# Two attention steps' scores issued as a pair behind each odd step's turned probabilities, in two of four branches

## The chip, the cores and the metric

The kernel runs on one core of a Trainium2 chip. Its time is the device time of that core in microseconds (us), and the median of several runs is taken. The engines of the core run their own instruction lists in order and meet at semaphores: TensorE (PE: matmuls, with its weight loads as PEld), VectorE (DVE), ScalarE (ACT), GpSimd (POOL) and SyncE (SP), which issues the transfers.

## What is computed

Two layers of a transformer block on 256 latent and 256 context tokens, 1024 channels wide, all in float32. Each layer is a half-step feed-forward, four attention branches side by side, merged by gates, and another half-step feed-forward:

```python
for l in range(DEPTH):                       # DEPTH = 2
    h = ffn_sublayer(h, ...)                 # latent and context tokens
    y_a = differential attention             # branch A
    y_b = neighbourhood attention + context  # branch B, 8 heads, a bias on latent keys
    y_c = grouped-query attention            # branch C, 8 query heads, 2 key heads, q and k normed
    y_d = sliding-window attention + sink    # branch D
    acc = sum_i sigmoid(u @ gate_i) * (y_i @ w_branch_i)
    h = h + mod * rms_norm(acc @ w_out)
    h = ffn_sublayer(h, ...)
```

In the second layer only the latent tokens are carried on, so queries and gates have 256 columns there and 512 in the first.

## The kernel before

**Products.** A weight tile ("unit") is 128 x 1024 float32. ACT rounds it to a high half (`split_high`, L321), DVE makes the rest as a low half (`split_low`, L327), two units ahead of use. TensorE then multiplies it in two parts: "high w" is 16 matmuls with the high half (L338 and L339 in turn), "low w" is 8 with the low half (L347). The low part ends the accumulation, and ACT empties the PSUM bank into `gate` or `proj` (`window_taken`, L1228 and L1230).

**A branch.** A `Branch` runs J attention steps, 16 in the first layer and 8 in the second. A step j is two heads (s = 0, 1) of 128 queries. In the first layer steps 0, 1, 4, 5, 8, 9, 12, 13 see 512 keys and the others 256; in the second layer all see 512. The stations of a step are:

- `scores(j)` on PE (L1155): two matmuls, each on 64 of the 128 rows of the array, into PSUM banks 0 and 1 for even j, 6 and 7 for odd j. It waits until the exponentials of step j-2 are done, since they read those banks.
- `row_max(j)` on DVE: in branch B a bias is added first for the steps with latent keys (L1454), then the row maximum (L1464) and its scaling (L1475).
- `exps(j)` on ACT (L1304, two, one for each head).
- `scale_probs(j)` on DVE: reciprocal (L1496) and two scalings (L1499).
- `flip(j)` on PE (L1165): transposes of the probabilities, which `keep_probs(j)` on ACT (L1314) copies out.
- `mix(p)` on PE (L1180), once for two steps: probabilities times values, followed by `high_of_out` (ACT, L1327) and `low_of_out` (DVE, L1505).

**Work between the steps.** Each branch also computes its gates (8 units) and the next branch's projections (6 units in B and in C). Those that are left when the steps begin (w from 3 up in both branches of the first layer, from 5 in B and from 6 in C of the second) are cut into their high and low parts and dealt out by `points`: point 0 before the steps, points 1+2j and 2+2j inside step j, a last one behind them. In these branches they all go to PSUM bank 5, so high w waits until ACT has emptied low w-1:

```python
banks = 1 if self.deep and w > self.ahead else 2
if w >= banks:
    pe.wait_ge(self.taken.sem, self.taken.at(w - banks + 1))
```

The points of branches B and C in the first layer are, as "step: point 1+2j / point 2+2j": 0: low 3 / high 4; 1: none / low 4; 2: high 5 / none; 3: low 5 / none; 4: high 6 / low 6; 5: none / high 7; 6: low 7 / none; 7: high 8 / none; 8: low 8 / high 9; 9: low 9 / none; 10: high 10 / none; 11: low 10 / none; 12: high 11 / low 11; 13: high 12 / none; 14: low 12 / none; 15: high 13 / none. In branch B of the second layer each odd step j = 1, 3, 5 has a low part before its flip and "high w, low w" (w = 7, 9, 11) at point 2+2j; each even step has only a high part, at point 2+2j. In branch C of the second layer they are: 0: low 6 / high 7; 1: low 7 / high 8; 2: low 8 / none; 3: high 9 / low 9; 4: high 10 / low 10; 5: high 11 / low 11; 6: high 12 / none; 7: low 12 / high 13.

The order on each engine is written out by hand in `tensor`, `scalar` and `vector`, and nothing reorders it.

Of the kernel before, what the change touches and what calls it, by code (L numbers as in the profile page):

```python
# [171 lines left out]
def past(k):  # L172

    return not isinstance(k, int) or k > 0
# [8 lines left out]
def build(nc, tokens, small, cond, weights, mods, na_rows, h_kept, c_kept, out, stop=None):  # L183
# [3 lines left out]
    with ExitStack() as ctx:  # L187
# [733 lines left out]
        class Branch(Stage):  # L921
# [4 lines left out]
            def __init__(self, layer, index, T, norm, before):  # L926
                self.l, self.index, self.b, self.T, self.norm, self.before = layer, index, BRANCHES[index], T, norm, before
                b = self.b
# [2 lines left out]

                self.deep = b != "A"
                self.early = 2 if self.deep else 1

                self.roped, self.normed = b != "B", b == "C"

# [9 lines left out]
                J = self.J = len(self.steps)  # L946
# [169 lines left out]
            def tensor(self, pe):  # L1116
                b, T, J, NP = self.b, self.T, self.J, self.NP
# [29 lines left out]
                def scores(j):  # L1147
                    t, q, key, nkeys = self.steps[j]
                    kt = t if self.nk == BT else 0
                    pe.wait_ge(self.part_made.sem, self.part_made.at(self.nk + t + 1))  # L1150
                    if past(j + 1 - self.early):
                        pe.wait_ge(self.expd.sem, self.expd.at(j + 1 - self.early))
                    for s in range(2):
                        rows = slice(s * HD, (s + 1) * HD)
                        m = pe.matmul(ps[:, self.score_bank(j) + s, 0:nkeys], q_all[rows, t, q:q + P], k_all[rows, kt, key:key + nkeys], start=True, stop=True)  # L1155
                    m.then_inc(self.scored.sem, 1)

                def flip(j):
                    nkeys = self.steps[j][3]
                    pe.wait_ge(self.probs.sem, self.probs.at(j + 1))  # L1160
                    if past(j):
                        pe.wait_ge(self.pt_made.sem, self.pt_made.at(j))
                    for s in range(1 if b == "A" else 2):
                        for c in range(nkeys // P):
                            m = pe.transpose(ps[:, 2 + s, c * P:(c + 1) * P], prob[:, j % 2, s, c * P:(c + 1) * P], ident)  # L1165
                    m.then_inc(self.flipped.sem, 1)
# [17 lines left out]
                def sub_sum(p):  # L1184

                    pe.wait_ge(self.sub_squared.sem, self.sub_squared.at(p + 1))
                    if p >= 2:
                        pe.wait_ge(self.sub_rstd.sem, self.sub_rstd.at(2 * p - 3))
                    pe.matmul(ps[:, 4 + p % 2, S_X:2 * S_X], ones[:, :], sq[:, p % 2, 0:S_X], start=True, stop=True).then_inc(self.sub_summed.sem, 1)
# [2 lines left out]
                    scores(j)  # L1192
                self.window_parts(pe, 0)
                for j in range(J):
                    if j + self.early < J:
                        scores(j + self.early)
                    self.window_parts(pe, 1 + 2 * j)
                    if b == "A" and j % 2 and j >= 3:
                        sub_sum((j - 3) // 2)
                    if j % 2 == 0 and j:  # L1200
                        mix(j // 2 - 1)
                    flip(j)
                    self.window_parts(pe, 2 + 2 * j)
                mix(NP - 1)
                for at, (w, part) in enumerate(self.points[2 * J + 1]):
# [55 lines left out]
            def scalar(self, act):  # L1261
                b, T, J, NP = self.b, self.T, self.J, self.NP
# [54 lines left out]
                def high_of_out(p):  # L1317
                    t, q, _, _ = self.steps[2 * p]
                    bank = 4 + p % 2
                    act.wait_ge(self.mixed.sem, self.mixed.at(p + 1))  # L1320
                    if b == "A":
                        act.activation(o_a[:, t, q:q + S_X], ps[:, bank, 0:S_X], ACT.Copy).then_inc(self.o_high.sem, 1)
                        if p >= 2:
                            act.wait_ge(self.sub_summed.sem, self.sub_summed.at(p - 1))
                        act.activation(sq[:, p % 2, 0:S_X], ps[:, bank, 0:S_X], ACT.Square).then_inc(self.sub_squared.sem, 1)
                        return
                    act.activation(q_high[:, t, q:q + S_X], self.out_of(p), ACT.Copy).then_inc(self.o_high.sem, 1)  # L1327
# [18 lines left out]
                exps(0)  # L1346
                self.window_results(act, 0)
                for j in range(J):
                    if j + 1 < J:
                        exps(j + 1)  # L1350
                    self.window_results(act, 1 + 2 * j)
                    keep_probs(j)
                    if j % 2 == 0 and j:
                        high_of_out(j // 2 - 1)
                    if b == "A":
                        for p in self.subs(j):
                            sub_root(p)
                        for p in self.subs(j - 1):
                            sub_high(p)
                    self.window_results(act, 2 + 2 * j)  # L1360
                high_of_out(NP - 1)
                if b != "A":
                    self.window_results(act, 2 * J + 1)
# [59 lines left out]
            def vector(self, dve):  # L1423
                b, T, J, NP = self.b, self.T, self.J, self.NP
# [21 lines left out]
                def row_max(j):  # L1446
                    t, q, key, nkeys = self.steps[j]
                    f = sum(step[2] == 0 for step in self.steps[:j])
                    both = ps[:, self.score_bank(j):self.score_bank(j) + 2]
                    dve.wait_ge(self.scored.sem, self.scored.at(j + 1))  # L1450
                    if b == "B" and key == 0:
                        n = self.l * 8 + f
                        dve.wait_ge(bias_landed[f % NA_SLOTS].sem, 16 * (n // NA_SLOTS + 1))
                        dve.scalar_tensor_tensor(out=both[:, :, 0:S_X], in0=na_bias[:, f % NA_SLOTS], scalar=1.0 / SCALE,  # L1454
                                                 in1=both[:, :, 0:S_X], op0=ALU.mult, op1=ALU.add).then_inc(self.masked.sem, 1)
                        dve.wait_ge(self.masked.sem, self.masked.at(f + 1))
                    if b == "D" and key == 0:
                        a = P - q
                        m = smv("mask", pattern="p (i s k) -> p i s k", i=2, s=2)[:, q // P]
                        dve.tensor_tensor(both[:, :, a:a + P], both[:, :, a:a + P], m, ALU.add).then_inc(self.masked.sem, 1)  # L1460
                        dve.wait_ge(self.masked.sem, self.masked.at(f + 1))
                    if past(j - 1):
                        dve.wait_ge(self.probs.sem, self.probs.at(j - 1))
                    dve.tensor_reduce(stat[:, j % 2, 0], both[:, :, 0:nkeys], AX.X, ALU.max).then_inc(self.maxed.sem, 1)  # L1464
                    dve.wait_ge(self.maxed.sem, self.maxed.at(j + 1))
                    if b == "D":
                        sink = smv("sink", self.l, DEPTH, "p (t s) -> p t s", s=2)[:, t]

                        dve.scalar_tensor_tensor(out=stat[:, j % 2, 5], in0=stat[:, j % 2, 0], scalar=SCALE, in1=sink,
                                                 op0=ALU.mult, op1=ALU.max).then_inc(self.capped.sem, 1)  # L1470
                        dve.wait_ge(self.capped.sem, self.capped.at(j + 1))
                        dve.tensor_tensor(stat[:, j % 2, 3], sink, stat[:, j % 2, 5], ALU.subtract).then_inc(self.sunk.sem, 1)
                        dve.tensor_scalar(stat[:, j % 2, 1], stat[:, j % 2, 5], -1.0, None, ALU.mult).then_inc(self.shifted.sem, 1)
                    else:
                        dve.tensor_scalar(stat[:, j % 2, 1], stat[:, j % 2, 0], -SCALE, None, ALU.mult).then_inc(self.shifted.sem, 1)  # L1475
# [46 lines left out]
                self.window_splits(dve, split_low, 0)  # L1522
                scale_probs(0)
                for j in range(J):
                    if j + self.early < J:
                        row_max(j + self.early)
                    self.window_splits(dve, split_low, 1 + 2 * j)
                    if j + 1 < J:
                        scale_probs(j + 1)
                    if b == "A":  # L1530
                        for p in self.subs(j - 1):
                            sub_scale(p)
                        for p in self.subs(j - 2):
                            sub_low(p)
                    elif j % 2 == 0 and j:
                        low_of_out(j // 2 - 1)
                    self.window_splits(dve, split_low, 2 + 2 * j)
                if b != "A":
                    low_of_out(NP - 1)
                    self.window_splits(dve, split_low, 2 * J + 1)  # L1540
                    return
# [343 lines left out]
```

## Time and profile before

| | |
|---|---|
| median of 3 runs | 2532.7 us (2530.32 to 2536.41) |
| span of the profiled execution | 2530.5 us |
| PE busy | 2428.9 us, 96% |
| DVE busy | 1581.3 us, 62% |
| ACT busy | 1064.8 us, 42% |

No time of its own stands beside the profiled execution's span; the span is 0.2 us from the fastest run and 2.2 us below the median, so the two are read as the same scale. In the timelines one row is one instruction or several alike ("x8"), with its start, its length, and in brackets the time for which its engine had been idle. Matmuls overlap, so on PE the distance from one start to the next start is what a piece of work takes, not the length in its row.

### The profile page before, as it was taken

The numbers are of one execution on the slowest core, as the hardware profiler recorded it, in microseconds if no ns is written. First come the engines' busy times: TensorE is split into PE (matmuls) and PEld (weight loads), VectorE is DVE, ScalarE is ACT, GpSimd is POOL, SyncE is SP. The second block draws the span as 40 slices with busy tenths as digits, with TensorE's granted clock in tenths as the row PEclk, the third lists the DMA queues.
The fourth block names the chain that finished last, engine by engine and source line by source line (L and its number), as shares of the span: only waits on it lengthen the run. The fifth ranks groups of instructions, "written<-read, shape, count | busy, mean of one in ns | idle before, by whom it ended". The sixth has DMA issues, their size and how long they took to land.

```text
span 2530.5 us, 31850 instructions
## 1 busy us (share of the span) xinstructions
PE 2428.9 (96%) x12584; PEld 1973.4 (78%) x12584; DVE 1581.3 (62%) x2620; ACT 1064.8 (42%) x1842; POOL 27.4 (1%) x43
## 2 busy tenths in 40 slices
PE   6999998999999999989999989999989999988998
PEld 3888886877767676768888868888868788778998
DVE  2798888355455557688887874333355456588654
ACT  5222235355454535462222342222354555556444
POOL 0000000000000000000000000000000000000000
PEclk9999999999999999999999999999999999999999
DMA  5556554321322112225655523322234243233554
GB/s 234 184 207 216 187 178 159 95 76 63 104 71 71 63 67 84 71 88 192 210 206 191 186 99 108 100 99 85 96 113 141 76 142 121 88 125 126 185 178 154
DMA packets 98069, 331.42 MB, mean 131 GB/s; under 512 B 11009, under 2 KB 12033, under 8 KB 97281
## 3 DMA queue, kind: packets, MB, share of 16 engines
q1 hardware_dynamic: 97922, 329.39, 38.4%
q8 instruction: 100, 1.64, 0.3%
q14 instruction: 47, 0.39, 0.0%
HBM read 323.06 MB, written 6.29 MB: 130 GB/s over the span
## 4 chain that ended last, share of the span: by engine, by line
PE 90%; DVE 4%; ACT 3%; issue 1%; DMA 1%; SPq 0%; POOL 0%; DVEq 0%; ACTq 0%
PE ps L347 26%; PE ps L338 24%; PE ps L339 24%; PE ps L649 5%; PE ps L1180 3%; PE ps L1155 3%; PE ps L1165 3%; DVE w_low L327 1%; ACT w_high L321 1%; ACT prob L1304 0%; PE ps L548 0%; DMA mod_first<-in_mods 0%; DVE stat L1464 0%; PE ps L1124 0%; ACT pt L1314 0%
## 5 line engine op out<-in xcount | busy, mean ns | idle before, releaser
L327 DVE TENSOR_TENSOR w_low<-raw,w_high 128x1024 fp32r<-128x1024 f32 (+1 forms) x488 | 551.7, 1136 | 495.3 <-ACT w_high L321 494.5
L321 ACT ACTIVATE w_high<-raw 128x1024 fp32r<-128x1024 f32 (+1 forms) x488 | 481.6, 990 | 762.1 <-DMA raw<-in_weights 761.9
L338 PE MATMUL ps<-u_high,w_high 128*128 128x512 f32 (+1 forms) x2208 | 771.0, 361 | 4.2 <-DVE acc L1421 1.4
L339 PE MATMUL ps<-u_low,w_high 128*128 128x512 f32 (+1 forms) x2208 | 762.6, 357 | 0.0
L347 PE MATMUL ps<-u_high,w_low 128*128 128x512 f32 (+1 forms) x2496 | 542.9, 362 | 4.8 <-DVE w_low L327 4.8
L347 PEld LDWEIGHTS ps<-u_high,w_low 128*128 128x128 f32 x2496 | 422.5, 190 | 91.6 <-issue 19.7
L338 PEld LDWEIGHTS ps<-u_high,w_high 128*128 128x128 f32 x2208 | 418.8, 190 | 89.4 <-issue 17.1
L339 PEld LDWEIGHTS ps<-u_low,w_high 128*128 128x128 f32 x2208 | 418.9, 190 | 58.1
L410 DVE CUSTOM_DVE_ANT_0 ps<-mod_raw,c_all,smalls 128x1024 f32<-128x1024 f32 x256 | 319.5, 1290 | 2.2 <-DMA mod_raw<-in_mods 1.7
L338 PE MATMUL ps<-hid_high,w_high 128*128 128x512 f32 (+1 forms) x704 | 249.0, 362 | 0.0
L339 PE MATMUL ps<-hid_low,w_high 128*128 128x512 f32 (+1 forms) x704 | 249.0, 362 | 0.0
L347 PE MATMUL ps<-hid_high,w_low 128*128 128x512 f32 (+1 forms) x704 | 161.6, 362 | 0.0
L338 PEld LDWEIGHTS ps<-hid_high,w_high 128*128 128x128 f32 x704 | 132.9, 189 | 20.6
L339 PEld LDWEIGHTS ps<-hid_low,w_high 128*128 128x128 f32 x704 | 132.9, 189 | 20.6
L1304 ACT ACTIVATE prob<-ps,stat 128x512 f32<-128x512 f32 (+1 forms) x192 | 116.5, 616 | 54.3 <-DVE stat L1475 54.3
L347 PEld LDWEIGHTS ps<-hid_high,w_low 128*128 128x128 f32 x704 | 122.5, 189 | 20.6
L1314 ACT ACTIVATE pt<-ps 128x1024 f32<-128x1024 f32 (+2 forms) x96 | 76.3, 795 | 145.0 <-PE ps L1165 144.7
L1464 DVE TENSOR_REDUCE stat<-ps 128x2 f32<-128x1024 f32 (+1 forms) x96 | 100.4, 1046 | 45.2 <-PE ps L1155 43.1
L649 PE MATMUL ps<-u_high,w_high 128*128 128x512 f32 (+1 forms) x288 | 89.7, 398 | 37.6 <-ACT u_high L586 37.6
L743 DVE TENSOR_TENSOR hid<-silu_g,ps 128x512 f32<-128x512 f32 (+1 forms) x88 | 54.4, 618 | 98.5 <-PE ps L347 98.2
L1155 PE MATMUL ps<-k_all,q_all 64*128 64x512 f32 (+1 forms) x384 | 93.7, 570 | 6.6 <-ACT prob L1304 6.4
L649 PEld LDWEIGHTS ps<-u_high,w_high 128*128 128x128 f32 x288 | 56.5, 205 | 51.3 <-issue 41.3
(151 smaller groups left out, 2258.5 us busy)
## 6 DMA issues: line engine op xcount, KB each, us to landing
raw<-in_weights SPq DMA_DIRECT2D x360, 512.0 KB, 3.5
mod_raw<-in_mods SPq DMA_DIRECT2D x128, 512.0 KB, 4.2
raw<-in_weights SPq DMA_DIRECT2D x64, 384.0 KB, 3.1
raw<-in_weights SPq DMA_DIRECT2D x64, 320.0 KB, 2.9
mod_first<-in_mods SPq DMA_DIRECT2D x16, 512.0 KB, 13.1
h_kept<-h SPq DMA_DIRECT2D x16, 256.0 KB, 2.0
na_bias<-in_na_rows SPq DMA_DIRECT2D x16, 256.0 KB, 4.0
h<-h_kept SPq DMA_DIRECT2D x2, 2048.0 KB, 8.0
```

The source lines that it names most:

```text
L321: act.activation(w_high[s][:, 0:width], raw[s][:, 0:width], ACT.Copy).then_inc(high_made.sem, 1)
L327: dve.tensor_tensor(w_low[s][:, 0:width], raw[s][:, 0:width], w_high[s][:, 0:width], ALU.subtract).then_inc(low_made.sem, 1)
L338: pe.matmul(o, w_high[s][:, w], x_high(x), start=first and a == 0, stop=False)
L339: pe.matmul(o, w_high[s][:, w], x_low(x), start=False, stop=False)
L347: done = pe.matmul(o, w_low[s][:, w], x_high(x), start=False, stop=last and a == len(terms) - 1)
L410: done = dve.tensor_tensor_reduce(out=ps[:, 4 + 2 * s:6 + 2 * s].rearrange("p a b -> p (a b)"), in0=mod_raw[i % MOD_SLOTS][:, :], in1=c_al ...
L649: pe.matmul(ps[:, banks[e], 0:W], w_high[SLOT_OF[self.n0 + e]][:, k], x[:, k, 0:W], start=k == 0 and x is u_high, stop=False)
L1155: m = pe.matmul(ps[:, self.score_bank(j) + s, 0:nkeys], q_all[rows, t, q:q + P], k_all[rows, kt, key:key + nkeys], start=True, stop=True)
L1165: m = pe.transpose(ps[:, 2 + s, c * P:(c + 1) * P], prob[:, j % 2, s, c * P:(c + 1) * P], ident)
L1304: e = act.activation(prob[:, j % 2, s, 0:nkeys], ps[:, self.score_bank(j) + s, 0:nkeys], ACT.Exp, bias=stat[:, j % 2, 1, s:s + 1], scale=S ...
L1314: act.activation(pt[:, j // 2 % 2, 0:ns, 0:nkeys // P, half], ps[:, 2:2 + ns, 0:nkeys].rearrange("p s (c q) -> p s c q", q=P), ACT.Copy).t ...
L1464: dve.tensor_reduce(stat[:, j % 2, 0], both[:, :, 0:nkeys], AX.X, ALU.max).then_inc(self.maxed.sem, 1)
```

## The change

In branches B and C the scores are no longer issued one step at a time at the head of each iteration. The first two are issued ahead as before; after that, each odd step j issues `scores(j + 1)` and `scores(j + 2)` together, right behind its flip. DVE takes the two row maxima together there. ACT and DVE do `exps(j + 1)` and `scale_probs(j + 1)` of an odd step at the end of the iteration, behind the work of point 2+2j; those of an even step stay where they were. Branches A and D are as before.

```diff
@@ Branch.__init__
                 self.early = 2 if self.deep else 1
+                self.paired = b in "BC"
@@ Branch.tensor
                 for j in range(J):
-                    if j + self.early < J:
+                    if j + self.early < J and not self.paired:
                         scores(j + self.early)
                     self.window_parts(pe, 1 + 2 * j)
...
                     flip(j)
+                    if self.paired and j % 2 and j + 1 < J:
+                        scores(j + 1)
+                        scores(j + 2)
                     self.window_parts(pe, 2 + 2 * j)
@@ Branch.scalar
                 for j in range(J):
-                    if j + 1 < J:
+                    if j + 1 < J and not (self.paired and j % 2):
                         exps(j + 1)
                     self.window_results(act, 1 + 2 * j)
                     keep_probs(j)
...
                     self.window_results(act, 2 + 2 * j)
+                    if j + 1 < J and self.paired and j % 2:
+                        exps(j + 1)
@@ Branch.vector
                 for j in range(J):
-                    if j + self.early < J:
+                    if j + self.early < J and not self.paired:
                         row_max(j + self.early)
                     self.window_splits(dve, split_low, 1 + 2 * j)
-                    if j + 1 < J:
+                    if self.paired and j % 2 and j + 1 < J:
+                        row_max(j + 1)
+                        row_max(j + 2)
+                    if j + 1 < J and not (self.paired and j % 2):
                         scale_probs(j + 1)
...
                     self.window_splits(dve, split_low, 2 + 2 * j)
+                    if j + 1 < J and self.paired and j % 2:
+                        scale_probs(j + 1)
```

On PE in branch B of the first layer, around low 4 and high 5 (`w_low_53` is low 4, `w_high_58` is high 5; L1155 are scores, L1165 transposes; a row without "x" is one matmul). Before:

```order
L339 MATMUL ps<-u_low,w_high_57 128x512
L1155 MATMUL ps<-k_all,q_all 128x256 x2
L1165 MATMUL ps<-smalls,prob 128x128 x8
L347 MATMUL ps<-u_high,w_low_53 128x512 x8
L1155 MATMUL ps<-k_all,q_all 128x512 x2
L338 MATMUL ps<-u_high,w_high_58 128x512
```

and in the changed kernel, where every line number below the edit is greater by 1 here:

```order
L339 MATMUL ps<-u_low,w_high_57 128x512
L1166 MATMUL ps<-smalls,prob 128x128 x8
L1156 MATMUL ps<-k_all,q_all 128x256 x4
L347 MATMUL ps<-u_high,w_low_53 128x512 x8
L338 MATMUL ps<-u_high,w_high_58 128x512
```

The scores of step 3 have moved behind the flip of step 1, to those of step 2, and the scores of step 4 have gone from between low 4 and high 5, which now touch.

On DVE in branch B of the first layer, around steps 8 and 9 (L1454 bias, L1464 maximum, L1475 its scaling, L1496 reciprocal, L1499 scaling of probabilities). Before:

```order
L1454 SCALAR_TENSOR_TENSOR ps<-na_bias,ps 128x2x256
L1464 TENSOR_REDUCE stat<-ps 128x2
L1475 TENSOR_SCALAR stat<-stat 128x2
L327 TENSOR_TENSOR w_low_53<-raw_49,w_high_57 128x1024
L1496 RECIPROCAL stat<-stat 128x2
L1499 TENSOR_SCALAR prob<-prob,stat 128x256 x2
L1505 TENSOR_TENSOR q_low<-ps,q_high 128x256
L1454 SCALAR_TENSOR_TENSOR ps<-na_bias,ps 128x2x256
L1464 TENSOR_REDUCE stat<-ps 128x2
L1475 TENSOR_SCALAR stat<-stat 128x2
L1496 RECIPROCAL stat<-stat 128x2
L1499 TENSOR_SCALAR prob<-prob,stat 128x512 x2
```

and changed:

```order
L1460 SCALAR_TENSOR_TENSOR ps<-na_bias,ps 128x2x256
L1470 TENSOR_REDUCE stat<-ps 128x2
L1481 TENSOR_SCALAR stat<-stat 128x2
L1460 SCALAR_TENSOR_TENSOR ps<-na_bias,ps 128x2x256
L1470 TENSOR_REDUCE stat<-ps 128x2
L1481 TENSOR_SCALAR stat<-stat 128x2
L1502 RECIPROCAL stat<-stat 128x2
L1505 TENSOR_SCALAR prob<-prob,stat 128x512 x2
```

Both maxima, with their biases, now stand ahead of the scaling of step 8; before, the maximum of step 8 had a step's other work between it and that scaling.

On ACT in branch B of the second layer, around step 2 (L321 high halves, L1228 the bank of a low part emptied into `gate`, L1304 exponentials, L1314 turned probabilities copied). Before:

```order
L321 ACTIVATE w_high_59<-raw_51 128x1024
L1304 ACTIVATE prob,stat<-ps,stat 128x512 x2
L1228 ACTIVATE gate<-ps 128x256
L1314 ACTIVATE pt<-ps 128x8x128
L321 ACTIVATE w_high_60<-raw_52 128x1024
L1228 ACTIVATE gate<-ps 128x256
L1304 ACTIVATE prob,stat<-ps,stat 128x512 x2
```

and changed:

```order
L321 ACTIVATE w_high_59<-raw_51 128x1024
L1232 ACTIVATE gate<-ps 128x256
L1318 ACTIVATE pt<-ps 128x8x128
L321 ACTIVATE w_high_60<-raw_52 128x1024
L1232 ACTIVATE gate<-ps 128x256
L1308 ACTIVATE prob,stat<-ps,stat 128x512 x4
```

The exponentials of step 2 (the first x2 before) have moved behind two emptied gates and one copy, and are now followed at once by those of step 3.

## Rows read from the trace of the kernel before

Groups 2 and 8 have these columns: stretch and its length, then busy time and number of instructions of PE, PEld, DVE, ACT and POOL, the granted TensorE clock, the share of DMA and GB/s.

**Rows 1.** The page: busy time of the engines, two groups of instructions.

```profile
PE 2428.9 (96%) x12584; PEld 1973.4 (78%) x12584; DVE 1581.3 (62%) x2620; ACT 1064.8 (42%) x1842; POOL 27.4 (1%) x43
...
L327 DVE TENSOR_TENSOR w_low<-raw,w_high 128x1024 fp32r<-128x1024 f32 (+1 forms) x488 | 551.7, 1136 | 495.3 <-ACT w_high L321 494.5
L321 ACT ACTIVATE w_high<-raw 128x1024 fp32r<-128x1024 f32 (+1 forms) x488 | 481.6, 990 | 762.1 <-DMA raw<-in_weights 761.9
```

**Rows 2.** Busy time by stretch: branch B of the first layer.

```profile
680.00:790.00 110.00, 108.57 (x557) 75.53 (x555) 55.68 (x110) 54.85 (x121) 0.00 (x0) 1.00 0.21 68
```

**Rows 3.** Timeline of PE, branch B of the first layer.

```profile
680.70 1.99 PE L1155 MATMUL ps<-k_all,q_all 64*128 64x512 f32 x8
682.62 0.50 PE L338 MATMUL ps<-u_high,w_high 128*128 128x512 f32 x1
...
697.28 1.13 PE L1155 MATMUL ps<-k_all,q_all 64*128 64x512 f32 x4
698.34 0.50 PE L338 MATMUL ps<-u_high,w_high 128*128 128x512 f32 x1
698.68 0.39 PE L339 MATMUL ps<-u_low,w_high 128*128 128x512 f32 x1
...
702.19 1.95 PE L1180 MATMUL ps<-pt,v_all 128*64 128x256 f32 x16
704.07 0.66 PE L1165 MATMUL ps<-smalls,prob 128*128 128x128 f32 x4
...
728.53 0.50 PE L338 MATMUL ps<-u_high,w_high 128*128 128x512 f32 x1
...
732.30 0.60 PE L1165 MATMUL ps<-smalls,prob 128*128 128x128 f32 x4
```

**Rows 4.** Timeline of ACT and PE where a bank is emptied.

```profile
697.39 0.60 ACT L1228 ACTIVATE gate<-ps 128x512 f32<-128x512 f32 x1 [0.81 <-PE ps L347]
...
2192.09 0.38 ACT L1230 ACTIVATE proj<-ps 128x256 f32<-128x256 f32 x1
...
2192.53 0.50 PE L338 MATMUL ps<-u_high,w_high 128*128 128x512 f32 x1 [0.47 <-ACT proj L1230]
```

**Rows 5.** Timeline of DVE and ACT behind the first two scores, same branch.

```profile
681.88 0.70 DVE L1454 SCALAR_TENSOR_TENSOR ps<-na_bias,ps 128x512 f32<-128x512 f32 x1 [3.18 <-PE ps L1155]
...
683.95 0.69 DVE L1454 SCALAR_TENSOR_TENSOR ps<-na_bias,ps 128x512 f32<-128x512 f32 x1
684.07 0.69 ACT L1304 ACTIVATE prob<-ps,stat 128x512 f32<-128x512 f32 x1 [1.63 <-DVE stat L1475]
...
685.93 0.17 DVE L1475 TENSOR_SCALAR stat<-stat 128x2 f32<-128x2 f32 x1
...
687.64 0.16 DVE L1496 RECIPROCAL stat<-stat 128x2 f32<-128x2 f32 x1
687.84 0.88 DVE L1499 TENSOR_SCALAR prob<-prob,stat 128x512 f32<-128x512 f32 x2
```

**Rows 6.** Timeline of ACT, branch B of the second layer.

```profile
2078.15 0.38 ACT L1228 ACTIVATE gate<-ps 128x256 f32<-128x256 f32 x1 [0.89 <-PE ps L347]
2078.43 0.68 ACT L1304 ACTIVATE prob<-ps,stat 128x512 f32<-128x512 f32 x1
...
2079.66 0.21 ACT L1304 ACTIVATION_READ_ACCUMULATOR prob<-ps,stat 128x1 f32 x1
```

**Rows 7.** Timeline of PE: first flips of B and C, second layer.

```profile
2067.63 1.29 PE L1165 MATMUL ps<-smalls,prob 128*128 128x128 f32 x8 [1.96 <-DVE prob L1499]
...
2161.94 0.33 PE L1165 MATMUL ps<-smalls,prob 128*128 128x128 f32 x1 [0.83 <-DVE prob L1499]
```

**Rows 8.** Busy time by stretch around waits of PE, second layer.

```profile
2068.00:2072.00 4.00, 4.00 (x23) 3.95 (x21) 3.58 (x7) 3.04 (x5) 0.00 (x0) 0.57 0.02 6
2145.00:2148.00 3.00, 0.48 (x4) 0.34 (x3) 2.98 (x8) 2.50 (x5) 0.00 (x0) 1.00 0.31 123
2148.00:2150.00 2.00, 2.00 (x19) 2.00 (x18) 1.45 (x3) 1.68 (x4) 0.88 (x1) 1.00 0.13 27
```

## The prediction, made before the changed kernel was run

> **What bounds the kernel now.** I read the page first: PE is busy for 2428.9 of 2530.5 us, DVE and ACT for 62% and 42% [rows 1]. Then the stretch of the first layer in which branch B runs its steps: PE is busy for 108.57 of 110.00 us there [rows 2]. So in the first layer nothing that DVE or ACT does in B and C is waited for; the stretch ends when PE has worked through its list. The change takes no matmul away. It can gain only what PE loses at the seams between pieces of different kinds, and it can lose wherever PE reaches a piece before its input or its bank is ready. For both I went to the timelines, where the distance between starts says what a piece costs.
>
> **What a seam costs.** A lone `scores` of 512 keys takes 1.06 us (697.28 to 698.34), two in a row 1.92 us (680.70 to 682.62) [rows 3]: side by side they save 2 x 1.06 - 1.92 = 0.20 us. The piece ahead of scores or of a mix pays as well: a high part takes 3.85 us ahead of a mix (698.34 to 702.19) and 3.77 us ahead of a flip (728.53 to 732.30), 0.08 us apart [rows 3]; I take the same for scores, which like the mix use half of the array each. The piece behind pays too: the first matmul of a product has 0.50 us where its neighbour has 0.39, 0.11 us [rows 3]. One seam less saves 0.20 + 0.08 + 0.11 = 0.39 us. After the change there are 7 pairs behind the first one in each first-layer branch, 3 in each second-layer branch, 20 in all. Two of these pairs are special (below); the other 18 save 18 x 0.39 = 7.0 us. All of it is PE time, so in the first layer it shortens the end directly.
>
> **What the moved scores covered: the bank.** Before, the scores of step 4 stood between low 4 and high 5. High 5 needs bank 5, which ACT empties only after low 4. Behind a low part's end ACT begins after 0.11 us (697.28, where the next PE piece starts, to 697.39) and takes 0.60 us for 512 columns or 0.38 for 256; PE goes on 0.06 us after ACT's end (2192.09 + 0.38 to 2192.53) [rows 3, 4]. With the 0.11 us of a first matmul that is 0.88 us for 512 columns and 0.66 for 256. Before, 1.06 us of scores hid it; now they are gone and the two parts touch. This happens at low 4/high 5 and low 11/high 12 in B and in C of the first layer: 4 x 0.88 = 3.5 us. In C of the second layer it happens at low 9/high 10, 0.66 us, and at low 10/high 11, where ACT must first finish the copy and the high half of step 4's pair, about 0.3 us more: 0.95 us. Together 5.1 us. The bounds are nothing, and 6 x 1.06 = 6.4 us if each place loses as much as the scores covered.
>
> The Trainium skill ("Perfetto Trace Analysis", Optimizing Tensor Performance, Matmuls) says that independent matmul groups should go round several PSUM banks so that emptying one overlaps the next group. Here all of them use bank 5, and only the work between them did the overlapping. By that rule the change is a step back at exactly these six places; the trace agrees with it in the wait of 0.47 us for ACT at 2192.53 [rows 4].
>
> **What the moved scores covered: the probabilities.** Between a pair's end and the next even flip DVE takes two maxima and then scales. Behind the first pair of branch B (PE is done at 682.62) DVE is through with both maxima at 685.93 + 0.17 = 686.10, 3.48 us later; reciprocal and scaling take 687.64 to 688.72, 1.08 us [rows 3, 5]. So the flip can begin 4.6 us behind the pair. I went through the points of the first layer and laid PE's pieces against that (high 3.85, mix of 512 keys 1.88 from 702.19 to 704.07, of 256 keys half of that, low half of a high part):
> - flip 8: only low 8 and a short mix, 3.0 us, against 4.6: PE waits 1.6 us in B. In C there is no bias (0.70 us for each maximum less), the flip can begin after 3.2 us, and PE waits 0.2 us.
> - flips 4 and 12: high 6 or 11 and a short mix, 4.8 us: just covered. Flips 2, 6, 10 and 14 have short steps and more than 3.8 us: covered.
> - flip 5 in B: `exps(5)` starts at 3.5 us and takes 1.44 [rows 5, 6], the high half 0.99, the low half 1.14 [rows 1], which DVE's list has ahead of step 5's scaling, then 1.08: 8.2 us. PE is there after 4.8 + 0.85 + 1.95 = 7.6: 0.6 us.
> - flip 0 in B: the scores of step 2 no longer stand ahead of it. PE arrives 3.77 + 1.83 us after 682.62, at 688.2, and the probabilities are ready at 688.77: 0.55 us.
>
> Together 3.0 us. If the cover at flips 4 and 12 fails too, a few tenths each are added.
>
> **What ACT's new order costs.** In branch B of the second layer the odd steps 1, 3 and 5 have high w and low w at point 2+2j. ACT now empties low w before `exps(j + 1)`, so the exponentials wait for PE's low part. From its end: 0.11 us, the emptying to 2078.43 (0.28), two exponentials to 2079.87 (1.44), reciprocal and scaling 1.08, and about 0.1 us for two hand-overs [rows 4 to 6]: 3.0 us. PE has only the mix of 1.88 us to do. It waits 1.1 us at flips 2, 4 and 6, 3.4 us in all. In the other places a low part at 2+2j is followed by a high part and this is hidden: in C of the second layer, for example, step 3's low 9 is followed by high 10 and a mix.
>
> **The start of the second layer's branches.** PE already waits for the first probabilities, 1.96 us in B and 0.83 in C [rows 7]. The scores of step 2 stood ahead of that flip, so their 1.06 us were free, and the flip's start is set by DVE and stays where it is. Now they are paid behind flip 1: the special pair costs 1.92 - 1.06 = 0.86 us in each branch, 1.7 us.
>
> **The clock.** Behind B's wait the granted clock is 0.57 for 4 us, the lower of its two levels (1.2 GHz) for most of it, and behind a stretch in which PE worked 0.48 of 3.00 us it stays at 1.00 [rows 8]. C's wait grows from 0.83 to about 1.9 us, as long as B's. 4.00 us at 0.57 do what 2.3 us do at the full clock, so such a fall costs 1.7 us. I count half of that, 0.8 us, since one row speaks for it and one against. The Trainium skill ("TensorE: Matmul & The Clock Gate", What's actually happening) says that the slow clock is the default and that activity releases it, so waits are what to look for; which of the two rows C will follow it does not decide here.
>
> **The sum.** -7.0 + 5.1 + 3.0 + 3.4 + 1.7 + 0.8 = +7.0 us. Against the profiled span of 2530.5 us that is 2537.5. The median of the runs is 2.2 us above that span, so the median of the changed kernel is forecast at 2532.7 + 7.0 = 2539.7 us, slower by 0.28%.
>
> **Rivals.**
> - The waits are half as long as I laid them out: hand-overs overlap, PE arrives later than my sums say. The 13.2 us of losses become 6.6 and the sum is 0: 2533. For it speaks that each wait is a difference of two sums of several microseconds; against it that each piece has its own row.
> - Faster: the seams. If a seam is worth more than 0.39 us, since its three parts may not be all, and ACT empties banks behind work that I did not see, 20 x 0.39 = 7.8 us come through with at most 3 us of waits: about 2528. It decides from the point where the six bank places cost nothing. The row at 2192.53 shows such a wait, so I give it little.
> - The clock: besides C's first flip there are new waits of 1.1 to 1.6 us in front of four flips. If each is followed by the low level, 5 x 1.7 = 8.5 us are counted instead of 0.8: about 2547. Against it: behind C's 0.83 us the clock did not fall, and B's fell behind more than these.
>
> **How the numbers follow.** Forecast 60% (2536 to 2543), half-size waits 21%, clock 13%, faster 6%. A measurement of this kernel tells about 0.2%, 5 us, from no change. The forecast case is beyond +5 us in four fifths of its range, the clock case always, the half-size case hardly: slower 0.63, same 0.31, faster 0.06. For the range I leave out the faster case and the upper half of the clock case: 2532.5 to 2546.
>
> **What the changed profile would show.** Pairs of scores at 1.92 us behind odd flips (or 1.06 for 256 keys); PE idle before high 5 and high 12 for the emptied bank; idle before flip 8 of B in the first layer, about 1.6 us, and none to speak of in C; three waits of about 1.1 us before flips 2, 4, 6 of B in the second layer; the first flips of both second-layer branches at the same distance from their scores as before. Wrong would be: no wait at high 5; B's second-layer span not longer by about 4 us; a clock below 1.00 in the first layer's branches; or a change outside B and C of more than 1 us.

## The result, and the profile after

The changed kernel takes 2539.58 us (median of 9 runs, 2538.95 to 2541.24) against 2532.5 us before (9 runs): ratio 1.0028, 95% interval 1.002 to 1.0037. It is slower by 0.28%, as forecast (2539.7 us).

On the page of the changed kernel the engines' busy times have hardly moved; the span has.

```profile
span 2539.5 us, 31850 instructions
PE 2425.3 (96%) x12584; PEld 1976.6 (78%) x12584; DVE 1581.6 (62%) x2620; ACT 1066.7 (42%) x1842; POOL 27.4 (1%) x43
```

Against [rows 1], PE is busy for 3.6 us less in a span that is 9.0 us longer: work has become cheaper and waits have come in. Next, the waits of PE, grouped by what ended them (time in total, times, the longest):

```profile
PE ps L1166 <- DVE prob L1505: 13.1, 10, 3.0
...
PE ps L338 <- ACT proj L1234: 3.0, 5, 0.7
...
PE ps L338 <- ACT gate L1232: 2.7, 4, 0.7
```

Before, the same three groups had 4.8, 0.5 and 1.3 us. The flips now wait 13.1 us for scaled probabilities and the high parts 5.7 us for ACT to empty a bank. Those are the two kinds of place that the forecast named.

To see where each microsecond went I cut four stretches, one for each branch that the change touches, from the start of its first scores to the start of the next branch's first transposes. Busy time and clock in these four stretches of the changed kernel (columns as in groups 2 and 8 of the rows ahead):

```profile
681.51:785.21 103.70, 98.72 (x522) 70.36 (x521) 53.11 (x107) 52.47 (x113) 0.00 (x0) 1.00 0.19 67
828.32:929.61 101.29, 98.25 (x522) 70.51 (x521) 48.24 (x100) 52.66 (x114) 0.00 (x0) 1.00 0.17 58
2060.88:2124.73 63.85, 56.78 (x377) 44.59 (x377) 37.14 (x62) 33.20 (x64) 0.00 (x0) 0.97 0.26 91
2159.98:2217.64 57.66, 53.03 (x354) 40.25 (x353) 31.04 (x53) 31.77 (x62) 0.00 (x0) 1.00 0.21 75
```

In every one PE is busy for less time than before (100.48, 100.48, 57.18, 53.73) and idle for more. Length of the stretch, before and after, beside what the terms of the forecast give for it:

| stretch | before | after | difference | forecast |
|---|---|---|---|---|
| B, first layer | 101.91 | 103.70 | +1.79 | +1.8 |
| C, first layer | 101.91 | 101.29 | -0.62 | -0.8 |
| B, second layer | 59.82 | 63.85 | +4.03 | +3.5 |
| C, second layer | 55.85 | 57.66 | +1.81 | +1.7, and 0.8 for the clock |

Together +7.0 us. The other 2.0 us of the difference between the two spans lie outside the four stretches, where both kernels have the same instructions: +0.8 ahead of B's first scores, -0.7 between C of the first layer and B of the second, +1.8 behind the last stretch. A part of it is the clock in branch D, which the change does not touch. From its first scores to its last, D of the first layer takes 64.01 us instead of 65.62: its first flip waits for 1.89 us (before 1.90), but the granted clock of the 4 us behind is 1.00 (before 0.57). D of the second layer takes 33.08 us instead of 32.25: it waits for 3.28 us (before 3.29), and the clock behind is 0.50 (before 0.62). So 0.8 of the last 1.8 us are the clock's, and the cause of the other 1 us stays open. From kernel to kernel below the first scores of B start anywhere from 679.9 to 681.5 us although nothing ahead of them differs, so differences of 1 to 2 us between two spans come without any edit. Lengths of stretches in which the clock does not fall repeat far better: that of branch A, which no kernel changes, is 120.32 to 120.35 us in all of them. The experiments are therefore read by stretches, each from one profiled execution.

Three places in the timeline show the mechanisms; of each only the rows that matter are shown. PE at low 4 and high 5 of B, first layer, with ACT's row between them:

```profile
696.24 2.11 PE L347 MATMUL ps<-u_high,w_low 128*128 128x512 f32 x8
698.38 0.60 ACT L1232 ACTIVATE gate<-ps 128x512 f32<-128x512 f32 x1 [2.08 <-PE ps L347]
699.03 0.50 PE L338 MATMUL ps<-u_high,w_high 128*128 128x512 f32 x1 [0.69 <-ACT gate L1232]
```

From low 4's start to high 5's are 2.79 us, where eight such matmuls take 1.82: 0.97 us for the bank. PE and DVE around the pair of steps 8 and 9 in the same branch:

```profile
732.12 1.99 PE L1156 MATMUL ps<-k_all,q_all 64*128 64x512 f32 x8
734.04 2.11 PE L347 MATMUL ps<-u_high,w_low 128*128 128x512 f32 x8
735.37 0.69 DVE L1460 SCALAR_TENSOR_TENSOR ps<-na_bias,ps 128x512 f32<-128x512 f32 x1
736.10 1.22 DVE L1470 TENSOR_REDUCE stat<-ps 128x2 f32<-128x1024 f32 x1
737.43 0.17 DVE L1502 RECIPROCAL stat<-stat 128x2 f32<-128x2 f32 x1
737.63 0.88 DVE L1505 TENSOR_SCALAR prob<-prob,stat 128x512 f32<-128x512 f32 x2
738.57 1.10 PE L1166 MATMUL ps<-smalls,prob 128*128 128x128 f32 x8 [1.41 <-DVE prob L1505]
```

The pair takes 1.92 us. Step 9's bias and maximum (735.37 to 737.43) run before step 8's scaling, and flip 8 begins 4.5 us behind the pair's end. And PE, ACT and DVE at flip 2 of B, second layer:

```profile
2080.20 1.95 PE L1181 MATMUL ps<-pt,v_all 128*64 128x256 f32 x16
2080.31 0.38 ACT L1232 ACTIVATE gate<-ps 128x256 f32<-128x256 f32 x1 [3.02 <-PE ps L347]
2080.59 0.68 ACT L1308 ACTIVATE prob<-ps,stat 128x512 f32<-128x512 f32 x1
2082.14 0.17 DVE L1502 RECIPROCAL stat<-stat 128x2 f32<-128x2 f32 x1 [0.39 <-ACT prob L1308]
2083.27 1.10 PE L1166 MATMUL ps<-smalls,prob 128*128 128x128 f32 x8 [1.12 <-DVE prob L1505]
```

ACT had been idle for 3.02 us until PE's low part ended at 2080.20; only then came the emptying and the exponentials. From there to the flip are 3.07 us.

### The profile page after: what moved, and what is told of

It is laid out like the page before. It is cut to its first block, busy times and chain, and to the rows that moved or that the text cites. A ratio compares the mean times of both kernels' runs of the same rounds, so it can differ in the third digit from the quotient of the medians.

```text
span 2539.5 us, 31850 instructions
## 1 busy us (share of the span) xinstructions
PE 2425.3 (96%) x12584; PEld 1976.6 (78%) x12584; DVE 1581.6 (62%) x2620; ACT 1066.7 (42%) x1842; POOL 27.4 (1%) x43
## 4 chain that ended last, share of the span: by engine, by line
PE 89%; DVE 4%; ACT 4%; issue 2%; DMA 1%; SPq 0%; POOL 0%; DVEq 0%; ACTq 0%
PE ps L347 26%; PE ps L338 24%; PE ps L339 24%; PE ps L649 5%; PE ps L1156 3%; PE ps L1181 3%; PE ps L1166 3%; ACT prob L1308 1%; DVE w_low L327 1%; DVE stat L1470 1%; ACT w_high L321 1%; DMA mod_first<-in_mods 0%; PE ps L548 0%; PE ps L1125 0%; ACT pt L1318 0%
## 5 line engine op out<-in xcount | busy, mean ns | idle before, releaser
L321 ACT ACTIVATE w_high<-raw 128x1024 fp32r<-128x1024 f32 (+1 forms) x488 | 481.5, 989 | 765.5 <-DMA raw<-in_weights 765.1
## 6 DMA issues: line engine op xcount, KB each, us to landing
mod_first<-in_mods SPq DMA_DIRECT2D x16, 512.0 KB, 13.1
```

The lines of the kernel that those rows point to most:

```text
L321: act.activation(w_high[s][:, 0:width], raw[s][:, 0:width], ACT.Copy).then_inc(high_made.sem, 1)
```

## The experiments

All lengths are those of the four stretches, in the order B and C of the first layer, B and C of the second. The changed kernel has 103.70, 101.29, 63.85, 57.66. Five of the kernels have a single time: ACT's order 2543.61 us, both orders 2535.62, no bias 2537.07, the bank covered 2536.24, DVE's order 2539.88. Beside the first four the kernel before took 2536.61 us, 4 us more than its median above, so single times do not tell these kernels apart.

**ACT's order alone, and both orders.** Which of the two lists held the probabilities back in B of the second layer? First ACT alone goes back to exponentials ahead of the point's work, in branch B:

```diff
@@ Branch.scalar
+                    if j + 1 < J and b == "B" and j % 2:
+                        exps(j + 1)
                     self.window_results(act, 2 + 2 * j)
-                    if j + 1 < J and self.paired and j % 2:
+                    if j + 1 < J and b == "C" and j % 2:
                         exps(j + 1)
```

> Stretches, from a branch's first scores to the next branch's first transposes (before / changed kernel): B and C of the first layer 101.91 / 103.70 and 101.91 / 101.29 us, B and C of the second 59.82 / 63.85 and 55.85 / 57.66 us. Here ACT in branch B does exps(j+1) of an odd step ahead of the work of point 2+2j, DVE as in the changed kernel. My theory: the wait of 1.12 us at flips 2, 4 and 6 of B in the second layer does not go, since DVE scales only behind the low half of the unit at that point, and ACT now makes that unit's high half after the exponentials (2.9 + 1.0 + 1.2 + 1.1 = 6.2 us behind the pair against PE's 4.9): 1.1 to 1.4 us each, stretch 63.8 to 64.7 us. Rival, ACT's order alone made the wait: stretch 60.5 us. The other three stretches stay within 0.3 us of the changed kernel.

Measured: 103.66, 101.29, 63.87, 59.11. The wait is still there, and DVE's rows show why:

```profile
2080.30 0.17 DVE L1483 TENSOR_SCALAR stat<-stat 128x2 f32<-128x2 f32 x1
2080.86 1.23 DVE L327 TENSOR_TENSOR w_low<-raw,w_high 128x1024 fp32r<-128x1024 f32 x1 [0.39 <-ACT w_high L321]
2082.00 0.16 DVE L1504 RECIPROCAL stat<-stat 128x2 f32<-128x2 f32 x1
2082.20 0.88 DVE L1507 TENSOR_SCALAR prob<-prob,stat 128x512 f32<-128x512 f32 x2
```

The low half of the next unit waits for ACT's high half and stands ahead of the reciprocal. The exponentials were early and it helped nothing: the flips wait for 1.14, 1.13 and 1.13 us. (C of the second layer grew by 1.5 us though nothing in it was changed; that is the clock, last section.)

With the same edit on DVE as well (`scale_probs(j + 1)` ahead of `window_splits(2 + 2j)` in B):

> In branch B both ACT and DVE do the even step's exponentials and scaling ahead of the work of point 2+2j. My theory: the scaling ends 4.6 us behind the pair, PE arrives after 4.9, so the three waits of 1.12 us go: B of the second layer 60.5 us instead of 63.85. Rival, something else holds PE there: above 62. B of the first layer: within 0.3 us of 103.70, since its waits hang on the two maxima.

Measured: 103.70, 101.24, 60.26, 57.64. The 3.6 us are back, a little more than 3 x 1.12, and DVE now goes from the second maximum straight to the reciprocal, with the split behind it:

```profile
2079.07 0.17 DVE L1483 TENSOR_SCALAR stat<-stat 128x2 f32<-128x2 f32 x1
2079.15 0.17 DVE L1504 RECIPROCAL stat<-stat 128x2 f32<-128x2 f32 x1
2079.35 0.88 DVE L1507 TENSOR_SCALAR prob<-prob,stat 128x512 f32<-128x512 f32 x2
2080.15 1.22 DVE L327 TENSOR_TENSOR w_low<-raw,w_high 128x1024 fp32r<-128x1024 f32 x1
```

**DVE's order alone**, the fourth corner (DVE's edit without ACT's):

> The missing quarter: in branch B DVE scales ahead of the split of point 2+2j, ACT does the exponentials behind the point's work as in the changed kernel. Theory, the exponentials wait for PE's low part all the same: B of the second layer 63.85 us as in the changed kernel. Rival, DVE's order alone made the wait: 60.3. B of the first layer 103.7.

Measured: 103.70, 101.29, 63.81, 57.64; flips 2, 4 and 6 wait 1.12 us each as before. So there are two chains that each reach the flip about 1.1 us late, one by ACT's wait for PE and one by DVE's wait for the split. Either alone makes the whole wait, and only moving both removes it. My forecast had named the first and not the second.

**Without the bias.** To see whether the waits in B of the first layer come from the two maxima on DVE:

```diff
@@ Branch.vector, row_max
-dve.scalar_tensor_tensor(out=both[:, :, 0:S_X], in0=na_bias[:, f % NA_SLOTS], scalar=1.0 / SCALE,
-                         in1=both[:, :, 0:S_X], op0=ALU.mult, op1=ALU.add).then_inc(self.masked.sem, 1)
+dve.scalar_tensor_tensor(out=both[:, :, 0:2], in0=na_bias[:, f % NA_SLOTS, :, 0:2], scalar=1.0 / SCALE,
+                         in1=both[:, :, 0:2], op0=ALU.mult, op1=ALU.add).then_inc(self.masked.sem, 1)
```

> The bias of branch B is added to 2 columns of each head instead of 256, the rest of the changed kernel is kept: two maxima come about 1.2 us earlier. My theory, the waits at flips 0, 5 and 8 of B in the first layer (0.43 + 0.40 + 1.41 us) come from DVE's two biased maxima: B of the first layer falls to C's 101.3 us. The three waits of 1.12 us in B of the second layer stay, since they hang on PE's low part: 63.1 us (0.7 off at the first flip), or 61.6 if the clock then stays high there. Rival, the waits in the first layer come from ACT's order: B stays above 103.

This kernel leaves out most of the bias, so its result is not the block's; it only shows what the bias costs. Measured: 101.52, 101.29, 63.34, 57.66. B of the first layer falls by 2.2 us to within 0.2 us of C. Flips 0 and 5 no longer wait, and flip 8 waits 0.49 us instead of 1.41 (C, which has no bias, waits 0.29 us there):

```profile
735.64 0.55 PE L1166 MATMUL ps<-smalls,prob 128*128 128x128 f32 x3 [0.49 <-DVE prob L1505]
```

In B of the second layer the three waits of 1.12 us stay, as they must if a low part of PE makes them.

**The bank covered.** Low and high parts are kept apart in B and C of the first layer:

```diff
@@ Branch.__init__, behind the points
+                if self.paired and J == 16:
+                    self.points[28] = self.points[27] + self.points[28]
+                    self.points[27] = []
@@ Branch.tensor
+                    if self.paired and J == 16 and j == 1:
+                        self.window_parts(pe, 4)
                     if self.paired and j % 2 and j + 1 < J:
                         scores(j + 1)
                         scores(j + 2)
-                    self.window_parts(pe, 2 + 2 * j)
+                    if not (self.paired and J == 16 and j == 1):
+                        self.window_parts(pe, 2 + 2 * j)
```

> In B and C of the first layer the pair of steps 2 and 3 stands behind low 4 instead of ahead of it, and high 12 goes from ahead of flip 13 to behind the pair of steps 14 and 15, so that no low part touches the next high part. My theory: each of the four places gives back 0.97 us: C of the first layer 99.4 us, B 101.8 to 102.3 (a new wait of up to 0.5 us at flip 13). Rival, the wait for the bank only moves to the next flip: both stay as they were, 101.3 and 103.7. The second layer is unchanged.

Measured: 102.43, 99.32, 63.87, 59.15 (the last by the clock again). C gives back 1.97 us, twice 0.97. B gives back 1.27, just less than expected, and has a new wait at flip 13:

```profile
695.39 1.13 PE L1159 MATMUL ps<-k_all,q_all 64*128 64x256 f32 x8
696.46 0.50 PE L338 MATMUL ps<-u_high,w_high 128*128 128x512 f32 x1
...
763.40 0.77 PE L1169 MATMUL ps<-smalls,prob 128*128 128x128 f32 x5 [0.41 <-DVE prob L1511]
```

The first two rows are the pair of steps 2 and 3, which now stands between low 4 and high 5: it takes 1.07 us, and high 5 follows without a wait. The new wait costs B more than its bracket: from the start of low 11 to flip 13 are 2.49 us, where a low part between two flips takes 1.94 (753.32 to 755.26 in the changed kernel). With these 0.55 us the two places should give back 1.4 us, and 0.1 us is not explained.

C of the first layer is now the cleanest reading of a seam: 101.91 - 99.32 = 2.59 us gained, and 0.29 us lost at flip 8, so seven pairs are worth 2.88 us, 0.41 each.

**A wait that both kernels had.** The first flips of the second layer waited in the kernel before too [rows 7]. This is the kernel before, with one swap on DVE:

```diff
@@ Branch.vector
+                if self.deep:
+                    scale_probs(0)
                 self.window_splits(dve, split_low, 0)
-                scale_probs(0)
+                if not self.deep:
+                    scale_probs(0)
```

> The kernel before, unpaired, with one swap: in B, C and D DVE scales step 0's probabilities ahead of the low half of point 0 instead of behind it. Theory: the first flip of B and C in the second layer waits for that scaling (1.96 and 0.83 us), and behind B's wait the clock is low for 4 us. B of the second layer falls from 59.8 to about 56.8 us (1.5 us earlier, and no fall of the clock), C from 55.85 to about 55.0. Total about -4 us, 2528.7. Rival: the low half is then late for PE and the gain is given back: within 1 us of before. D: unknown, 0 to -1 us.

Measured: 2524.18 us (median of 7 runs) against 2531.55 (11 runs of the kernel before, taken beside it), ratio 0.9971, interval 0.9961 to 0.9982. B and C of the first layer 101.91 and 101.90, of the second 56.68 and 54.80: -3.1 and -1.05 us, as expected. First flips of B and of C, second layer:

```profile
2062.70 0.55 PE L1165 MATMUL ps<-smalls,prob 128*128 128x128 f32 x3 [0.34 <-DVE prob L1499]
...
2154.48 1.04 PE L1165 MATMUL ps<-smalls,prob 128*128 128x128 f32 x8
```

The total was better than expected by about 3 us, and branch D has it: from its first scores to its last the first layer takes 62.35 us instead of 65.62, the second 30.49 instead of 32.25. I had given D up to 1 us. In the first layer its first flip had waited 1.90 us, with a granted clock of 0.57 in the 4 us behind; now it waits 0.17 us and the clock stays at 1.00. About half of the 3.27 us is that fall: the changed kernel has the old wait there without a fall, and takes 64.01 us. In the second layer the gain is not the swap's: PE's long wait, for ACT before the scores of the third step, is 3.29 us as before, and only the clock behind it differs (1.00 instead of 0.62). The kernel with all mends has the same instructions in D, and there the clock fell again.

**The best of both.** The swap, and pairs only in C of the first layer with the bank covered (the two edits above and `self.paired = b == "C" and T > S_X`):

> That swap, and pairs only in C of the first layer, with the bank covered there: C of the first layer 99.4 us instead of 101.91. Total -6.5 us against before, 2526, ratio 0.9974. Rival, seams are worth nothing outside of the stretch in which they are counted: -4 us as with the swap alone.

Measured: 2522.7 us (5 runs), ratio 0.9963, interval 0.995 to 0.9977. The stretches are 101.91, 99.36, 56.69, 54.80: the pairs keep their 2.5 us in C. The difference of the medians to the swap alone is 1.5 us, and the two intervals overlap, so by whole times the pairs' share is not shown; by the stretch it is. The total was again better than expected by about 2 us, and in D of the second layer the clock stayed at 1.00 here too.

**All pairs, all mends.** The changed kernel with the three mends together:

> Pairs in B and C of both layers as in the changed kernel, with all three mends: B's exponentials and scaling first, low and high parts kept apart in the first layer, step 0 scaled ahead of the split. Theory, from the stretches so far: B of the first layer 102.0 us (102.43 less the 0.43 at flip 0), C 99.3, B of the second 60.26 - 1.5 = 58.8, or 57.3 if the clock stays high behind its first flip, C of the second 57.66 - 2.1 = 55.6. Against the kernel with pairs only in C of the first layer (101.91, 99.36, 56.69, 54.80) that is 1.5 to 3 us more: about 2525, no better than it, ratio to before 0.997 to 0.998. Rival, with all waits mended the seams pay everywhere: 2518 or less.

Measured: 2529.86 us (11 runs), ratio 0.9988, interval 0.9979 to 0.9997; stretches 105.64, 99.33, 57.15, 56.20. Three are near what was expected, B of the first layer misses by 3.6 us, and with it the total, by about 5. Two mends collide there. ACT now has `exps(2)` ahead of emptying low 4, and the scores of step 2 stand behind low 4, so the emptying waits for a maximum of scores that PE issues later. ACT and PE at this place:

```profile
696.48 0.47 ACT L1314 ACTIVATE prob<-ps,stat 128x256 f32<-128x256 f32 x1 [2.40 <-DVE stat L1489]
...
697.39 0.59 ACT L1238 ACTIVATE gate<-ps 128x512 f32<-128x512 f32 x1
...
698.04 0.50 PE L338 MATMUL ps<-u_high,w_high 128*128 128x512 f32 x1 [2.10 <-ACT gate L1238]
```

High 5 waits 2.10 us and then itself takes 5.46 us instead of 3.87: the granted clock of those 4 us is 0.58. So of the 3.6 us about 2 are the wait and 1.6 the clock behind it. No further kernel was made of it: even with B at 102.0 no stretch would be shorter by more than 0.03 us than in the kernel with pairs only in C of the first layer (101.91, 99.36, 56.69, 54.80).

## Why the prediction was right

- **The seam.** Forecast 0.39 us for each pair, measured 0.41 in C of the first layer. In B of the second layer it was less: behind flip 1 that stretch grew by 3.2 us while the three waits cost 3 x 1.19 = 3.6 us (3.07 instead of 1.88 us from the mix to the flip), which leaves 0.2 us for each of the two ordinary pairs. In C of the second layer that stretch grew by 0.96 us while the bank cost 1.69, which leaves 0.37 us for each.
- **The bank.** 0.88 us forecast for 512 columns, 0.97 measured. For 256 columns 0.66 and 0.95 forecast, 0.74 (1.70 instead of 0.96 us at low 9) and 0.95 (1.91 at low 10) measured. The kernel with the bank covered shows that this was the cause and that the wait does not simply move on, but for the wait at flip 13 in B. The upper bound of 6.4 us was set too high: at low 11/high 12 of the first layer the cover was one step's scores of 256 keys (764.11 to 764.87 in B before, with a wait of 0.05 us for the bank), not 1.06 us. No other term uses it.
- **The probabilities, first layer.** Flip 8 of B 1.6 forecast, 1.41 measured; of C 0.2 and 0.29; flip 5 of B 0.6 and 0.40; flip 0 of B 0.55 and 0.43. Together 3.0 and 2.5 us. Flips 4 and 12 were covered, as said. The kernel without the bias shows that the two maxima make B's waits.
- **ACT's order, second layer.** 1.1 us at each of three flips, measured 1.12 in the bracket and 1.19 from start to start. The size was right, and the cause incomplete: DVE's split held the flip back for just as long.
- **The start of the second layer's branches.** Forecast 0.86 us. From the first scores to the end of flip 1, with the scores of steps 2 and 3 done, B takes 16.25 us instead of 15.45 and C 14.03 instead of 13.18: 0.80 and 0.85.
- **The clock.** I counted 0.8 us, half a fall, for C's first flip. Its wait grew to 2.28 us, more than the 1.9 of the forecast, but in the measured trace the clock did not fall: high 7 behind that flip takes 1.99 us. In two of the kernels that share this stretch it did fall, and the stretch was 1.5 us longer.
- **The sum.** The terms without the clock give +6.2 us, the four stretches +7.0: the seams brought 6.4 us instead of 7.0 (in B of the first layer 1.94 + 2.24 - 1.79 = 2.39, 0.34 for each pair), the bank cost 5.6 instead of 5.1 and ACT's order 3.6 instead of 3.4, and the probabilities cost 2.5 instead of 3.0. That the median matches the forecast to 0.1 us is luck; the spans differ by 9.0 us, the medians by 7.1.
- **Outside B and C.** The prediction called a change of more than 1 us there a sign of being wrong, and this sign came: +2.0 us in sum, in D alone -1.6 and +0.8. Where the traces show its cause it is the clock behind unchanged waits, a term that the forecast counted at C's first flip only. It does not touch the mechanisms in B and C.

The rival with waits of half size falls with the table of stretches, the faster one with the six bank waits, all there. The clock rival did not come: the granted clock of the first layer's stretches, with the wait of 1.41 us, stays at 1.00, and so does that of B in the second layer from flip 2 to the end, with the waits of 1.12 us.

## What to carry to other kernels

Moving an instruction out of a gap is also moving it out of the place where it hid something: list for each moved piece what stood on either side of it and what that neighbour will now wait for, on PE (the bank) and on the engines whose lists move with it. Here the pieces became cheaper by 0.2 to 0.4 us for each pair, as intended, and the cover that they had given was worth about twice as much. When a wait is to be taken away, look for a second chain that ends at the same moment before trusting the edit, and put two good mends together only after asking whether one has moved the input of the other.

## What the runs showed of the hardware that was not expected

**The same wait, with and without a fall of the clock.** C of the second layer has the same instructions in the changed kernel and in five of the experiments, and in each of these PE waits 2.28 or 2.29 us before its first flip. The 4 us behind it, in the changed kernel and then in the kernel with ACT's order alone:

```profile
2167.28:2171.28 4.00, 3.96 (x34) 3.97 (x35) 1.76 (x4) 1.97 (x2) 0.00 (x0) 1.00 0.09 36
```

```profile
2167.13:2171.13 4.00, 3.96 (x25) 3.96 (x26) 1.76 (x4) 1.97 (x2) 0.00 (x0) 0.69 0.11 45
```

The granted clock is 1.00 in one and 0.69 in the other, so partly at the lower level (1.2 GHz), and the stretch is 57.66 us against 59.11. The kernel with the bank covered fell too (0.69, 59.15 us); those with both orders, without the bias and with DVE's order alone did not (57.64 to 57.66 us). Behind waits of 3.02 us in B it fell each time, behind 1.12 to 1.41 us never. Branch D shows both levels too. Behind a wait of 1.89 or 1.90 us at its first flip in the first layer the clock fell in the kernel before and in that with ACT's order, and in five others with this wait it did not. Behind a wait of 3.27 to 3.29 us in its second layer it fell in eight kernels and not in two. Here are the 4 us behind that wait, with the swap alone and with all mends, whose D has the same instructions:

```profile
2230.55:2234.55 4.00, 4.00 (x24) 2.46 (x24) 3.86 (x10) 3.43 (x8) 0.00 (x0) 1.00 0.12 22
```

```profile
2234.66:2238.66 4.00, 4.00 (x15) 2.50 (x16) 3.86 (x10) 2.33 (x7) 0.00 (x0) 0.57 0.00 0
```

So in these kernels a wait of about 2 to 3 us is a lottery worth 1.5 us or so, and a difference of that size between two kernels means nothing before the clock's column has been read. The Trainium skill ("TensorE: Matmul & The Clock Gate", What's actually happening) has the clock set by how busy the engine was lately. The falls behind waits agree with it; that one and the same wait is followed by both levels is more than that sentence tells.

**The price of lone scores between other matmuls.** Two lone scores take 2.12 us, a pair 1.92, and with what the neighbours pay a lone entry costs 0.41 us. With 20 pairs that is what the change could bring at most, some 8 us of 2532. That the scores' use of half the array is the reason is not shown. The first matmul of a product takes 0.50 us behind scores, but also 0.48 us behind a flip, which uses the whole array (727.83 in the changed kernel), and 0.39 us behind another product.
